# Splitting all own blocks ahead of the first two rotations

**Profiler page.** How to read it: one execution, slowest core, us unless ns; L and a number is a source line. 1 busy time by engine, 2 the same in 40 slices (tenths; PEclk the granted TensorE clock), 3 DMA queues, 4 the chain that set the end, 5 groups by cost and what they waited for, 6 DMA issues and landing times.

```text
span 524.7 us, 8473 instructions; the slowest of 8 cores (520.6 to 524.7 us)
## 1 busy us (share of the span) xinstructions
PE 509.6 (97%) x2543; PEld 417.5 (80%) x2543; DVE 307.3 (59%) x505; ACT 270.1 (51%) x494; POOL 77.1 (15%) x109
## 2 busy tenths in 40 slices
PE   8799999999999999999999899999999999999995
PEld 7678887877878888867778788878888888888884
DVE  3588657744743333367777876846657554468414
ACT  4579545653532222225687675855926537156411
POOL 1031432341321211100023221100000000000001
PEclk9999999999999999999999999999999999999998
DMA  7997434433211112200200197659676666656602
GB/s 188 312 310 231 140 112 147 125 126 127 85 47 45 45 46 68 69 0 1 81 1 2 21 279 225 201 142 308 183 186 187 181 197 178 191 174 193 191 19 80
DMA packets 36469, 71.43 MB, mean 136 GB/s; under 512 B 4037, under 2 KB 7621, under 8 KB 36426
## 3 DMA queue, kind: packets, MB, share of 16 engines
q1 hardware_dynamic: 36426, 70.90, 44.5%
HBM read 69.83 MB, written 1.05 MB: 135 GB/s over the span
## 4 chain that ended last, share of the span: by engine, by line
PE 91%; DMA 4%; DVE 2%; issue 1%; ACT 1%; SPq 1%; DVEq 0%; POOLq 0%; POOL 0%; ACTq 0%
PE ps L1402 26%; PE ps L1404 25%; PE ps L1403 25%; PE ps L1559 4%; PE ps L1534 3%; DMA own_raw<-w_dq 2%; PE ps L1447 2%; PE ps L1543 2%; DMA own_raw<-w_kva 2%; PE ps L1532 1%; PE ps L1630 1%; PE ps L1488 1%; PE ps L1510 1%; PE ps L1500 1%; DVE tops L1129 0%
## 5 line engine op out<-in xcount | busy, mean ns | idle before, releaser
L1402 PE MATMUL ps<-wkv_hi,xt_hi 128*128 128x512 f32 x256 | 102.7, 401 | 0.1
L1404 PE MATMUL ps<-wkv_hi,xt_lo 128*128 128x512 f32 x256 | 100.0, 391 | 0.0
L1403 PE MATMUL ps<-wkv_lo,xt_hi 128*128 128x512 f32 x256 | 99.8, 390 | 0.0
L1184 DVE SCALAR_TENSOR_TENSOR ring_lo<-ring_raw,first_block,ring_hi 128x512 fp32r<-128x512 f32 x96 | 66.5, 749 | 13.6 <-ACT ring_hi L800 13.3
L1402 PE MATMUL ps<-ring_hi,h_hi 128*128 128x512 f32 x176 | 69.0, 392 | 0.0
L1404 PE MATMUL ps<-ring_hi,h_lo 128*128 128x512 f32 x176 | 68.6, 390 | 0.0
L1403 PE MATMUL ps<-ring_lo,h_hi 128*128 128x512 f32 x176 | 68.5, 389 | 0.0
L800 ACT ACTIVATE ring_hi<-ring_raw,first_block 128x512 fp32r<-128x512 f32 x96 | 61.9, 720 | 9.7 <-DMA ring_raw<-w_gu 9.6
L1073 DVE TENSOR_TENSOR keys<-ps,keys 64x512 fp32r<-64x512 f32 x32 | 22.1, 689 | 71.9 <-ACT keys L719 71.7
L1402 PEld LDWEIGHTS ps<-wkv_hi,xt_hi 128*128 128x128 f32 x256 | 48.1, 188 | 11.7 <-issue 2.3
L1404 PEld LDWEIGHTS ps<-wkv_hi,xt_lo 128*128 128x128 f32 x256 | 48.0, 188 | 10.5
(11 more groups left out here) (167 smaller groups left out, 854.8 us busy)
## 6 DMA issues: line engine op xcount, KB each, us to landing
ring_raw<-w_gu SPq DMA_DIRECT2D x88, 256.0 KB, 3.2
ring_raw<-w_down SPq DMA_DIRECT2D x44, 256.0 KB, 3.3
xn_sb<-xn SPq DMA_DIRECT2D x17, 512.0 KB, 5.9
xt_raw<-xt SPq DMA_DIRECT2D x14, 512.0 KB, 3.4
ring_raw<-w_out SPq DMA_DIRECT2D x12, 256.0 KB, 8.4
own_raw<-w_qa SPq DMA_DIRECT2D x8, 256.0 KB, 11.8
wkv_raw<-w_kd SPq DMA_DIRECT2D x8, 256.0 KB, 10.3
wkv_raw<-w_vd SPq DMA_DIRECT2D x8, 256.0 KB, 11.0
```

Of the source, the lines that this page charges most:

```text
L1184: dve.scalar_tensor_tensor(lo, raw, gain, hi.bitcast(F32), ALU.mult, ALU.subtract).then_inc(tail_split, 1)
L1402: pe.matmul(to, a_hi, b_hi, start=first, stop=False)
L1403: pe.matmul(to, a_hi, b_lo, start=False, stop=False)
L1404: return pe.matmul(to, a_lo, b_hi, start=False, stop=last)
```

**Old kernel.**

| what | value |
| --- | --- |
| median of 3 runs | 524.43 us (524.36 to 524.88) |
| the profiled execution's own time | 526.38 us |
| its span (slowest core) | 524.7 us |
| TensorE busy | 509.6 us, 97% |
| VectorE busy | 307.3 us, 59% |
| ScalarE busy | 270.1 us, 51% |
| GpSimd busy | 77.1 us, 15% |
| mean granted TensorE clock, the cores | 0.996 to 0.999 |

**Reference program.**

```
h = rms_norm(x, norm_mix_pre)
qa, ka, va, qd, kd, vd = split(h @ w_in)      # 512, 128, 128, 512, 512, 512 columns
qa, ka, qd, kd = rope(...)                    # x1*c - x2*s, x2*c + x1*s per head of 64
out_a = swa_sink_attention(qa, ka, va, sinks)
out_b = diff_attention(qd, kd, vd, lam, subln, lambda_init)
x = x + rms_norm(concat(out_a, out_b) @ w_out, norm_mix_post)
h = rms_norm(x, norm_ffn_pre)
x = x + rms_norm((silu(h @ w_gate) * (h @ w_up)) @ w_down, norm_ffn_post)
```

**Patch.** The row tiles for the squares of the two own tiles are loaded behind own blocks 15 and 17, not 11 and 13. ScalarE squares them behind blocks 18 and 21, not 13 and 15. VectorE takes the remainders of all own blocks ahead of the first two rotations, not of the first 16 alone. TensorE turns the two results inside the first key projection, not between the first two key-value products of the window.

```diff
             for u in range(KC, OWN_UNITS):
                 load_own(u)
 
-                if u == OWN_RING - 1:
+                if u == 2 * KC - 1:
                     load_xn(0)
-                if u == OWN_RING + 1:
+                if u == 2 * KC + 1:
                     load_xn(1)
...
             for u in range(4, OWN_UNITS):
                 hi_own(u)
-                if u in (OWN_RING + 1, 2 * KC - 1):
-                    square((u - OWN_RING) // 2)
+                if u == 2 * KC + 2:
+                    square(0)
+                if u == 2 * KC + 5:
+                    square(1)
...
-            for u in range(4, 2 * KC):
+            for u in range(4, OWN_UNITS):
                 lo_own(u)
             rope_parts(0)
             rope_parts(1)
-            for u in range(2 * KC, OWN_UNITS):
-                lo_own(u)
             for n in range(KV_UNITS):
                 lo_kvw(n)
...
             own_kva(0)
-            turn(0)
-            turn(1)
             own_kva(1)
             for i in range(TILES - 2):
-                if i == 1:
+                if i == 0:
+                    project(i, 0, 0, 2)
+                    turn(0)
+                    project(i, 0, 2, KC)
+                    turn(1)
+                elif i == 1:
                     project(i, 0, 0, 1)
```

**Predicted.** TensorE, busy for 97% of the span, was taken to bound the kernel. Late key projection 0.7, turns 0.9 and GpSimd's addition 0.2 summed to 1.8 us more, giving 526.2 us, range 524.8 to 527.1.

**Effect.** The kernel needs nearly the same time, 0.39% more.

The changed kernel took 527.00 us (median of 7 runs, 526.21 to 528.25). The kernel before, run beside it, took 525.23 us; the ratio is 1.0039 with a 95% interval of 1.0027 to 1.0052, so the change costs 2.05 us (1.4 to 2.7) on 525.23. In a later set of 12 runs it took 527.52 us, ratio 1.0031 (1.0017 to 1.0046). In some executions of either kernel one die ran at a lower clock (0.81 in one, which took 595.86 us); the medians count them, the ratios and the mean spans do not.

The account below looks back on a forecast made before the run.

Parts of the forecast that it names:

- TensorE idles little for the rotations, under 1 us: Remainders of blocks 16 to 23 no longer stand behind two rotations on VectorE; TensorE idled under 1 us for that.
- The last own blocks land no earlier: Block 23 lands 36.69 us into the run; its bytes stand behind the same other transfers after the change.
- Block 23 is rounded 1.2 us later: On ScalarE, two squares between blocks 18 and 23 move block 23's rounding from 37.3 to near 38.5 us.
- The key projection begins 0.7 us late: VectorE does two rotations before the first key weights, so TensorE begins the key projection near 42.9 instead of 42.20 us.
- The turns, 0.87 us, come behind it: TensorE's turns stood ahead of 42.20 us and now come behind the key projection's start; counted as 0.9 us lost.
- about 0.3 us would remain if the squares cost nothing: Case in which ScalarE's two squares cost nothing: about 0.3 us of the loss remains, within the bound.
- GpSimd's addition may cost another 0.2 us: GpSimd's addition for the second rotation now runs beside the key weights and may cost another 0.2 us.

**Why the time rose, and where the prediction missed.**

The direction was right: slower, and for the two reasons named, squares in front of the last own blocks and rotations with GpSimd's addition in front of the key weights. Forecast was 1.8 us more; measured were 2.05 us on the slowest core, and 2.1 us on the mean core over all executions (2.65 us in the profiled ones). The forecast time, 526.2 us, was worked out from 524.43 us; beside the measured 527.00 us the kernel before took 525.23 us, so it started 0.8 us too low. That the sum came so near is in part luck: the cost of the addition was put 0.8 us too low, and the rest of the sum 0.4 us too high.

The span averaged over the eight cores and over 11 or 12 executions (the mean core), less that of the kernel before in the same set:

| kernel | mean core, us more than before (95%) |
| --- | --- |
| the changed kernel | 2.13 (1.9 to 2.3) |
| with the squares and their loads put back | 0.81 (0.6 to 1.0) |
| with GpSimd's second addition cut to 32 of 512 columns | 1.16 (0.9 to 1.4) |
| with both | 0.16 (-0.1 to 0.4) |
| the kernel before with the turns moved alone | 0.05 (-0.2 to 0.3) |

**Main cause.** The last own block and the first key weights are the two things that TensorE waits for in this stretch, and the change puts work ahead of both. (1) ScalarE rounds blocks 18 to 23 with two squares between them; with these and their loads put back, 1.3 us came back. From the start of block 18 to that of block 23 it needs 4.12 and 4.10 us on the mean of the cores with the squares there, 3.15 us before and 2.71 us in the changed kernel with the squares and their loads put back. In that kernel TensorE was through with block 23 at 35.85 us instead of 37.2 to 37.9. (2) GpSimd's addition for the second rotation now runs beside the second remainder of the key weights, and VectorE stands still for it; this costs 1.0 us. That remainder takes 1.77 to 1.80 us on all eight cores, the others 0.74 us. TensorE, which is only one block behind there, waits 0.71 to 0.77 us on seven of eight cores. With the addition cut to 32 of 512 columns that wait was gone on every core. With both taken away, TensorE began the second tile's key projection at 53.57 us, against 53.97 before and 56.6 in the changed kernel, and the mean core was back within 0.2 us of the kernel before.

**"TensorE idles little for the rotations, under 1 us": right in size.** In the kernel before TensorE waited 0.25 to 0.83 us at block 17 on seven of eight cores, behind the two rotations and the long remainder described below. With the new order and the squares put back it was through with block 23 0.3 us earlier than before, and 0.8 us earlier with the addition cut short too; single cores scatter by more than that at this point.

**"The last own blocks land no earlier": right.** With the loads of the row tiles behind blocks 15 and 17, ScalarE began block 12 at 20.22 instead of 21.75 us and block 16 at 27.19 instead of 28.95 us, but block 18 at 31.26 instead of 31.01 us. Before block 18 the same bytes have passed either way. Earlier blocks came early to a TensorE that wasn't waiting for them.

**"Block 23 is rounded 1.2 us later": right**, 1.22 and 1.38 us (34.16 to 35.38 and 35.54 us).

**"The key projection begins 0.7 us late": possible, not settled.** It began 0.26 us late in one execution and 1.00 us in the other, and 0.29 us early in the kernel with the addition cut short, which acts behind that point. They stand on different starts: the scatter of the first transfers is as large as this term.

**"The turns, 0.87 us, come behind it": right as an account of where TensorE's work lies, not as a loss.** The turns are the same work in either place. Moved alone in the kernel before, they made the first key projection begin 0.73 us earlier and left the time at 0.9996 (0.9974 to 1.0017) and the mean core at 0.05 us more. The sum could count them only because it took the start of the projection, with them already out of the way, as late. Start of the projection and turns together were 1.6 us of the forecast; with the addition cut short, which leaves these two, the mean core lost 1.16 us. The forecast also said that about 0.3 us would remain if the squares cost nothing; its own terms give 0.6 us (1.8 - 1.2), and with the squares and their loads put back 0.81 us remained.

**"GpSimd's addition may cost another 0.2 us": the term that was mis-sized.** In the profiles it costs 0.7 us (the projections of the first tile without turns took 12.15 us on the mean of two executions, 11.44 with the addition cut short) to 1.0 us (12.37 against 11.37 with the squares put back). On the mean core the addition cost 1.0 us (2.13 less 1.16), five times the forecast: this is the step that failed. The trace of before had the number. VectorE's remainders of the own blocks on core 3 there, 30 to 40 us:

```profile
L1005 DVE SCALAR_TENSOR_TENSOR own_lo<-own_raw,first_block,own_hi x8: 472/474/1514, 30.6 to 36.0; 128x256 fp32r<-128x256 f32 x8
```

One of eight took 1514 ns where the median is 474, 1.04 us more, with the same addition beside it. The forecast rested on a group of seven with a mean of 0.56 us, in which that one was hidden; the longest of the group was the figure to ask for. Before, the collision fell on own block 17, where TensorE waited up to 0.83 us; the change moved it to a place where VectorE is no more than one block ahead of TensorE. GpSimd's rows of the changed kernel, core 3, show the other side:

```profile
38.11 1.30 POOL L600 TENSOR_TENSOR rope_c<-rope_c,rope_s 128x512 f32<-128x512 f32 x1 [1.93 <-DVE rope_s L1045]
39.55 1.67 POOL L600 TENSOR_TENSOR rope_c<-rope_c,rope_s_own 128x512 f32<-128x512 f32 x1
49.55 3.77 POOL L594 TENSOR_TENSOR halo_lo<-halo_raw,halo_hi 128x1024 fp32r<-128x1024 f32 x1 [8.34 <-ACT halo_hi L668]
```

The first addition runs beside a rotation, whose operands come from PSUM and one table, and keeps its 1.30 us; the second, beside the key weights, takes 1.67. The remainder of the halo tile, 2.41 us before, takes 3.77 here: its first 1.5 us run beside the last remainders of the key weights, which VectorE ends at 51.05 us on this core, and which were done by 49.11 us before, ahead of it. TensorE waits 0.23 to 0.25 us for it on all eight cores of this profile, where it waited 0.19 us on one before. The Trainium skill, "SBUF — State Buffer", section "Who interferes with whom", says that a VectorE instruction with two inputs in SBUF contends with a GpSimd instruction that reads SBUF, because they share a read interface. The trace agrees: the remainders have two such inputs, and one that began behind the addition was held up; the rotations were not.

What stays open: about 0.4 us between the last own block and the third key-value product (15.30 us with both causes taken away, 14.88 before), of which the wait for the halo tile is about half; how the 1.3 us divide between the squares and the place of their loads, which were only put back together (on every core of both profiles of the changed kernel ScalarE needed 4.09 to 4.30 us from block 18 to 23, against 2.0 to 3.8 us with both put back, which speaks for the squares); and why the granted clock of TensorE fell in the first 50 us, to 0.78 to 0.96 in stretches of 10 us, on three of eight cores in each of the two profiles of the changed kernel and on none in the profile before (with the turns moved alone two cores showed 0.83).

**What to carry to other kernels.**

Work that is moved to relieve one wait lands ahead of another consumer: write down for both places who is waiting and how far ahead the producer is. Here the old place cost TensorE under 1 us and the new one has hardly any slack. Ask a group of equal instructions for its longest member, not its mean: one remainder of 1.5 us among eight of 0.47 us was the price of the collision, there to be read before the change. And when single cores scatter by 2 us at the start, compare means over the cores of the same event, and spans over all cores and executions: the slowest core's time left the two causes with overlapping intervals, the mean core told them apart.

**What the runs showed that was not expected.**

VectorE stops for GpSimd's addition instead of sharing with it. On core 5 of the changed kernel the addition runs from 40.84 to 42.50 us. The first remainder of the key weights, begun at 40.61 us, still takes its 0.74 us, and the addition 0.36 us longer than alone; the second remainder, begun at 41.27 us, ends at 43.06 us, 0.56 us behind the addition, so most of its 0.74 us of work was done after it. The longest remainder was 1.77 to 1.80 us on each of the eight cores in all three kernels with the full addition there (the changed one, its second execution, and the one with the squares put back).

Two added ScalarE passes near 32 us in the kernel before made the attention near 270 us 0.9 us longer on every core, with the same instructions there. The cause is the same kind of collision: one VectorE product of 0.75 us took 1.75 us beside a GpSimd subtraction which, in the kernel before, began too late to hold it up. It can fall the other way too: on core 7 in the second execution of the changed kernel, and on core 5 of the kernel before with only the turns moved, a collision near 288 us that all other cores have did not happen, and the part behind the second tile's key projection took 467.2 and 467.6 us instead of 468.3 us. So a collision of two engines can come or go by a shift of a few tenths of a microsecond far from where the edit acts, and a time without the table of stretches would have been taken as a confirmation.
